# A hybrid decoder layer on eight cores: a shorter block inverse, another order in front of a scan, and the scan without its matrix w

## The chip, the cores and the metric

The kernel runs on the eight cores of one Trainium2 chip. Every core computes the last 64 of the 512 tokens that fall to it by itself; what the last tokens need of earlier ones (keys, values, the state of a recurrence) it computes over its whole window, and the cores exchange nothing. Each core has TensorE (matrix products), VectorE and ScalarE (elementwise work, copies out of the banks), GpSimd (POOL in the profile), and SyncE (SP), whose queue here does little but issue loads. The metric is the device time of the slowest core, in microseconds (us).

## The reference

One layer: a mixer of two branches, cross-attention into 256 memory rows, and a SwiGLU feed-forward net, with a LayerNorm after each. The change touches the first branch, a gated delta rule over chunks, and the order of some work of the second, an attention with a compressed and a window part.

```python
def gated_delta_rule(q, k, v, g, beta):          # per chunk and head
    a_mat = strict_lower((k * beta) @ k.T * decay)
    t_inv = inverse(eye + a_mat)
    u = t_inv @ (v * beta)
    w = t_inv @ (k * beta * exp(gc))
    ...
    def step(state, inp):
        v_new = u_c - w_c @ state
        o_c = q_c @ state + a_c @ v_new
        state = state * exp(gl_c) + k_tail.T @ v_new
```

## The kernel before

**Tiling.** A core takes its window of 512 tokens as four chunks (R = 4) of 128 and four heads (H = 4) of 128. 14 window tiles (`N_WIN`: four of keys, four of values, six for the second branch, kept in `nsaT`) are projected by matmuls in pieces of lower precision (L485 to L487). From the keys and values (`kvT`) come, over the whole window: `ktail` and `kdec` (keys with two decays), `vnat` (values), and `A2T`, the strict triangle per chunk and head (L1408).

**The inverse** of each 128 by 128 unit triangle is made in two ways. Its 16 by 16 blocks on the diagonal are inverted on VectorE (`inverse_of_blocks`): four copies gather quarters (L1421), a transpose lays one block beside the other, sizes 2, 4 and 8 are doubled by product and sum (L1448 to L1451; four pairs of size 2, two of size 4, one of size 8, each by four operations), a second transpose (L1457) and four copies (L1460) lay them back into `Xinv`. POOL copies parts of `A2T` (`A2Todd`, L451) once the last window tile is done. Then three rounds of doubling run on TensorE, each with half products (L708), turns of the odd pieces (L716, copied by VectorE, L1478, and back by ScalarE) and merges (L724), after which VectorE subtracts (`merged`). The result is `Yinv`.

**What lies between.** Ahead of the first merges TensorE turns the second branch's values (L684), does the compression (L693, 64 products with the `cmp` weights), a selection (L739) of its copied result (`hc4`, ScalarE) and a sum of squares (L741). VectorE meanwhile rotates two key tiles (`rope_keys`, L1470 to L1473), runs the convolution of the queries, and ScalarE copies values (L1118) and rows.

**The scan** over the four chunks. First `w` is made for all: kdec times Yinv (L795), copied negated by ScalarE (`wTneg`, L1162). A chunk's corrected values are Yinv times `vnat` (`v_intra`, L811) plus `wTneg` times the state (L832) in one bank; VectorE scales them (`vnew`, L1605), TensorE multiplies with `ktail` (L850, counted by `st_ps`), and VectorE adds the state (L1615). Between them go turns and products of the second branch's probabilities (`turn_probs`, `branch`).

**The order of the loads.** All weights come by SP's queue, L376, in one written order (`STREAM`): window tiles and own projections (win, q, zn, ga, gb), cmp, upb and upa, mix, xq, xk, xv, xo, mostly 1 MiB each, and behind them 24 loads of the first FFN matrices (16 of 1 MiB, 8 of 0.75) and 11 `down` loads. A load needs a slot of 8 KiB per partition. Six slots form a ring, each free when its last reader is done; twelve more (`FRESH`) lie where other tensors lay before, so that SP waits for their last use (the waits from L400 to L420): the kernel holds xq 0 for `kq_ps`, xq 1 for the last product of L795 (`wt_ps`), xq 2 for the third state product (`st_ps`, 3), xq 3 for the fourth `v_ps`. As SP works in order, one load that waits holds all behind it.

## Time and profile before

| | |
|---|---|
| time, median of 3 runs | 349.48 us (349.44 to 349.78) |
| the profiled execution | 348.92 us |
| its span on the slowest core (0) | 347.2 us; the eight cores 342.6 to 347.2 |
| granted clock of TensorE, mean of core 0 | 0.981 |
| TensorE busy | 315.8 us, 91% of the span |
| VectorE, ScalarE, POOL busy | 165.1 (48%), 105.5 (30%), 38.0 us (11%) |
| moved by DMA | 93.96 MB, mean 271 GB/s |

The profile shows one execution on its slowest core. TensorE's share is an average over stages with different limits, and a matmul that waits inside a chain of loads counts as little as one that is late. What ends the span is read from the chain of waits, then stage by stage from the busy times of stretches, and the waits in front of single operations from the timelines. In the rows below "x" is the number of instructions that a row joins, "banks" are TensorE's output banks, and "[4.84 <-ACT hc L1124]" is idle time of the engine just before, with what ended it.

### The profile page before, as it was taken

How to read it: one execution, taken by the hardware profiler on the slowest of the kernel's cores; microseconds unless marked ns; L12 is line 12 of the kernel's file. 1: busy time of each engine (PE TensorE's matmuls, PEld its weight loads, DVE VectorE, ACT ScalarE, POOL GpSimd, SP SyncE). 2: the span in 40 equal slices, each digit the busy share in tenths (PEclk: the TensorE clock that was granted, in tenths of full speed). 3: DMA queues.
4: the chain of work that ended last, by engine and by line, in shares of the span. 5: the costliest groups of instructions: out<-in, count | busy, mean ns of one | idle time of the engine just before them, and what ended most of it. 6: DMA issues, size and time to landing. Idle time of an engine off the chain costs nothing.

```text
span 347.2 us, 4579 instructions; the slowest of 8 cores (342.6 to 347.2 us)
## 1 busy us (share of the span) xinstructions
PE 315.8 (91%) x1886; PEld 193.0 (56%) x1886; DVE 165.1 (48%) x339; ACT 105.5 (30%) x188; POOL 38.0 (11%) x28
## 2 busy tenths in 40 slices
PE   8898999999999999639999998999998999998663
PEld 7667866665776665639798733337953433342110
DVE  1639999986557399978996333001301200020003
ACT  2514438456426104434451400134112200041000
POOL 0002522322205403000200000000000000000000
PEclk9999999999999999967999999999999999999998
DMA  6999560835569294996794999999999999999980
GB/s 109 374 361 333 193 244 1 309 122 194 224 190 341 98 348 149 291 322 238 243 299 146 292 316 331 348 347 345 332 345 332 352 320 321 338 355 344 334 314 32
DMA packets 14357, 93.96 MB, mean 271 GB/s; under 512 B 1600, under 2 KB 2112, under 8 KB 4352
## 3 DMA queue, kind: packets, MB, share of 16 engines
q1 hardware_dynamic: 13680, 89.74, 76.6%
q0 software_dynamic: 656, 3.93, 3.4%
q8 instruction: 15, 0.25, 0.3%
q14 instruction: 6, 0.05, 0.0%
HBM read 93.40 MB, written 0.26 MB: 270 GB/s over the span
## 4 chain that ended last, share of the span: by engine, by line
PE 70%; DVE 13%; DMA 12%; ACT 2%; issue 2%; DVEq 0%; SPq 0%; ACTq 0%
PE banks L514 15%; DMA slot<-ffn_down 9%; PE banks L966 8%; PE banks L485 7%; PE banks L487 6%; PE banks L486 6%; DMA xraw<-xT 3%; PE banks L971 3%; PE banks L918 2%; PE banks L902 2%; PE banks L948 2%; PE banks L724 2%; PE banks L554 1%; DVE diag L1450 1%; PE banks L703 1%
## 5 line engine op out<-in xcount | busy, mean ns | idle before, releaser
L485 PE MATMUL banks<-xh,wlo 128*128 128x512 f32 x112 | 44.8, 400 | 2.5 <-DVE xl L1265 1.4
L486 PE MATMUL banks<-xl,whi 128*128 128x512 f32 x112 | 43.7, 390 | 0.0
L487 PE MATMUL banks<-xh,whi 128*128 128x512 f32 x112 | 43.7, 390 | 0.0
L433 POOL TENSOR_TENSOR wlo<-slot,whi 128x1024 fp32r<-128x1024 f32 x11 | 27.5, 2497 | 69.0 <-ACT whi L1008 69.0
L966 PE MATMUL banks<-slot,xnT 128*64 128x512 f32 x128 | 28.9, 593 | 0.1
L986 PE MATMUL banks<-slot,hT 128*64 128x512 f32 x88 | 20.8, 601 | 8.0 <-DMA slot<-ffn_down 8.0
L1644 DVE BATCH_NORM_STATS2 small<-banks 128x6 f32<-128x512 f32 x3 | 2.1, 700 | 52.8 <-PE banks L986 30.3
L1295 DVE SCALAR_TENSOR_TENSOR kvT<-pads,cst,kvT 128x512 f32<-128x512 f32 x24 | 26.0, 1084 | 0.9
L485 PEld LDWEIGHTS banks<-xh,wlo 128*128 128x128 f32 x112 | 21.0, 188 | 9.7 <-issue 3.0
L487 PEld LDWEIGHTS banks<-xh,whi 128*128 128x128 f32 x112 | 21.0, 188 | 4.6
L486 PEld LDWEIGHTS banks<-xl,whi 128*128 128x128 f32 x112 | 21.0, 188 | 4.1
L514 PE MATMUL banks<-slot,xo 128*64 128x512 f32 x96 | 22.6, 602 | 0.0
L1684 DVE TENSOR_TENSOR hH<-silu_t,banks 128x512 f32<-128x512 f32 (+1 forms) x3 | 1.8, 641 | 37.9 <-PE banks L966 37.3
L986 PEld LDWEIGHTS banks<-slot,hT 128*64 128x64 f32 x88 | 5.6, 136 | 23.1 <-DMA slot<-ffn_down 15.4
L966 PEld LDWEIGHTS banks<-slot,xnT 128*64 128x64 f32 x128 | 9.1, 137 | 16.5 <-issue 16.2
L1008 ACT ACTIVATE whi<-slot 128x1024 fp32r<-128x1024 f32 x14 | 14.7, 1053 | 6.4 <-DMA slot<-stream 6.2
L1197 ACT ACTIVATE small<-small,cst 128x1 f32<-128x1 f32 x3 | 0.9, 294 | 45.7 <-DVE small L1650 45.7
L514 PE MATMUL banks<-slot,yT 128*64 128x512 f32 x64 | 14.2, 595 | 0.2 <-ACT yT L1189 0.2
L1019 ACT ACTIVATE nsaT<-banks 128x512 f32<-128x512 f32 x6 | 3.6, 594 | 31.0 <-PE banks L487 31.0
L1241 ACT ACTIVATE silu_t<-banks 128x512 f32<-128x512 f32 (+1 forms) x3 | 1.6, 560 | 35.3 <-PE banks L966 33.4
L514 PEld LDWEIGHTS banks<-slot,xo 128*64 128x64 f32 x96 | 6.1, 136 | 11.1 <-issue 11.0
L1668 DVE TENSOR_REDUCE small<-banks 128x1 f32<-128x256 f32 x2 | 0.8, 424 | 23.3 <-PE banks L902 23.3
(329 smaller groups left out, 519.3 us busy)
## 6 DMA issues: line engine op xcount, KB each, us to landing
slot<-stream SPq DMA_DIRECT2D x48, 1024.0 KB, 11.0
slot<-ffn_main SPq DMA_DIRECT2D x16, 1024.0 KB, 20.5
slot<-ffn_down SPq DMA_DIRECT2D x11, 1024.0 KB, 31.9
slot<-ffn_rest SPq DMA_DIRECT2D x8, 768.0 KB, 21.7
slot<-stream SPq DMA_DIRECT2D x2, 512.0 KB, 8.2
xraw<-xT SPq DMA_DIRECT2D x2, 512.0 KB, 10.5
mT<-memT POOLq DMA_DIRECT2D x1, 1024.0 KB, 7.9
mN<-memN POOLq DMA_DIRECT2D x1, 1024.0 KB, 7.1
```

Of the source, the lines that this page charges most:

```text
L433: pool.tensor_tensor(wlo[:, n % 2, :], slots[at][:, (n % 2) * KD * P:(n % 2 + 1) * KD * P], whi[:, n % 2, :].bitcast(F32), ALU.subtract).t ...
L485: mm(ps, lo[:, c], xh[:, k, :], start=k == 0, stop=False)
L486: mm(ps, hi[:, c], xl[:, k, :], start=False, stop=False)
L487: last = mm(ps, hi[:, c], xh[:, k, :], start=False, stop=k == KD - 1)
L514: last = mm(pb[bank][head(hf, T), :], lhsT(2 * i + k), w[:, 1024 * k + 512 * hf:1024 * k + 512 * hf + 512], start=i == first and k == 0, s ...
L724: last = mm(pb[h][:, chunk(m)], Yodd[:, h, m, :], Zodd[:, h, m, :, :].rearrange("p g j -> p (g j)"), start=True, stop=True)
L902: last = mm(pb[4 + g][:, 0:ML], qkT[:, k, 2 * g:2 * g + 2, :].rearrange("p h t -> p (h t)"), mT[:, k, :], start=k == 0, stop=k == KD - 1)
L966: last = mm(pb[FF_BANK[i][b]][head(hf, T), :], x, w[:, 1024 * b + 512 * hf:1024 * b + 512 * hf + 512], start=k == 0, stop=k == KD - 1)
L971: last = mm(pb[FF_BANK[u][2]][head(hf, T), 0:FB[2]], x, w[:, 768 * u + 384 * hf:768 * u + 384 * hf + 384], start=k == 0, stop=k == KD - 1)
L986: last = mm(pb[7][head(hf, T), :], hT[:, j, f, :], w[:, 1024 * f + 512 * hf:1024 * f + 512 * hf + 512], start=False, stop=j == JF - 1 and ...
L1008: act.activation(w_buffers(n)[0], slots[SLOT[at]][:, (n % 2) * KD * P:(n % 2 + 1) * KD * P], ACT.Copy).then_inc(w_hi, 1)
L1295: ins = dve.scalar_tensor_tensor(out=kvT[:, n, :], in0=pads[:, n % 4, 13 + tap:13 + tap + S], scalar=vecT[:, c:c + 1], in1=kvT[:, n, :], o ...
```

## The change

Five edits go together.

- **Slots.** `kdec` goes, and its 8 KiB become the slot of zn 0; SP waits for window tile 2 ahead of it. The `FRESH` slots behind are dealt out anew: xq 0 waits for the inverse's last products (`x_ps`, 12), xq 1 lies on the keys (`BT`, which xq 0 had) and waits for the third keys times state (`ks_ps`, 3), xq 2 waits for `st_ps` 3 as before, xq 3 for `r_done` 12, xk 0 for the fourth `v_ps`, and xk 3 comes back into the ring.
- **Window tiles.** The two tiles of rotary keys come first of the six, and VectorE rotates one ahead of the third key tile and one after the decay sums' low parts. The compression's blocks are built after the decay differences.
- **The block inverse.** The quarter copies at both ends are split between ScalarE and VectorE. Sizes 2, 4 and 8 take 7, 7 and 4 operations (16, 8 and 4 before), on tiles padded by one row so that the pairs of a size are reached with one stride; at size 2 each of the three products and sums that come in two pieces is issued without a wait between the pieces.
- **Merges ahead of the compression.** TensorE's order is now: half products, two turns of odd pieces, compression, two more turns, the turns of the values (into other banks), selection, sum of squares, merges. Heads go in the order 2, 3, 0, 1 in the first round, ScalarE's copies follow, and the second round's odd pieces are copied once all heads are merged.
- **No w.** v_new is Yinv times what is left: `v_left` = `vnat` - exp(gc) x (keys times state). TensorE computes keys times state, VectorE four operations per step, TensorE then Yinv times `v_left`.

```diff
-FRESH = {("gb", 3): 6, ("mix", 3): 7, ("xq", 0): 8, ("xq", 1): 9, ("xq", 2): 10, ("xq", 3): 11, ("xk", 0): 12, ("xk", 1): 13,
-         ("xk", 2): 14, ("xk", 3): 15, ("ff", 8): 16, ("ff", 9): 17}
+FRESH = {("zn", 0): 6, ("gb", 3): 7, ("mix", 3): 8, ("xq", 0): 9, ("xq", 1): 10, ("xq", 2): 11, ("xq", 3): 12, ("xk", 0): 13,
+         ("xk", 1): 14, ("xk", 2): 15, ("ff", 8): 16, ("ff", 9): 17}
...
-        SLOT_AT = [RT + 8 * n for n in range(NRING)] + [BT + 8, BT + 16, BT, GT + 32, GT + 16, GT + 24, XT + 8, XT + 16,
+        SLOT_AT = [RT + 8 * n for n in range(NRING)] + [GT + 32, BT + 8, BT + 16, XT + 16, BT, GT + 16, GT + 24, XT + 8,
...
-            loads(("q", 0), ("gb", 3))
+            loads(("q", 0), ("zn", 0))
+            sp.wait_ge(win_ps, 3)
+            loads(("zn", 0), ("gb", 3))
...
+            sp.wait_ge(x_ps, H * len(LEVELS))
+            load(PLACE["xq", 0])
+            sp.wait_ge(ks_ps, R - 1)
             sp.wait_ge(kq_ps, 1)
-            load(PLACE["xq", 0])
-            sp.wait_ge(wt_ps, H)
             load(PLACE["xq", 1])
             sp.wait_ge(st_ps, R - 1)
             load(PLACE["xq", 2])
+            sp.wait_ge(r_done, H * (R - 1))
+            load(PLACE["xq", 3])
             sp.wait_ge(v_ps, R)
-            loads(("xq", 3), ("xk", 2))
+            load(PLACE["xk", 0])
...
             for h in range(H):
                 half_products(0, h)
+            pe.wait_ge(a2_done, H)
+            for k in range(2):
+                turn_odd(0, k, FIRST_ORDER[k])
+            pe.wait_ge(blk_done, 5)
+            for half in range(2):
+                compress(half)
+            for k in (2, 3):
+                pe.wait_ge(own_turned, (1, 3)[k - 2])
+                turn_odd(0, k, FIRST_ORDER[k])
+            pe.wait_ge(own_out, 4)
...
+            pe.wait_ge(vs_done, 2)
...
-                    last = mm(pb[h][:, chunk(c)], kdec[:, h, chunk(c)], Yinv[:, h, chunk(c)], start=True, stop=True)
-                last.then_inc(wt_ps, 1)
...
+            def key_states(c):
+                pe.wait_ge(v_done, 2 * c)
+                for h in range(H):
+                    if h % 2 == 0:
+                        pe.wait_ge(st_done, 2 * (c - 1) + h // 2 + 1)
+                    last = mm(pb[(c + 1) % 2][:, head(h)], kvT[:, h, chunk(c)], state[:, h, :], start=True, stop=True)
+                last.then_inc(ks_ps, 1)
+            def v_news(c):
+                for h in range(H):
+                    if c == 0:
+                        pe.wait_ge(yi_done, 3 * H + h + 1)
+                        left = vnat[:, h, chunk(c)]
+                    else:
+                        pe.wait_ge(r_done, H * (c - 1) + h + 1)
+                        left = v_left[:, h, :]
+                    last = mm(pb[c % 2][:, head(h)], Yinv[:, h, chunk(c)], left, start=True, stop=True)
+                last.then_inc(v_ps, 1)
...
+            v_news(0)
+            pe.wait_ge(cs_p, 2)
...
+            turn_probs(0)
+            states(0)
+            key_states(1)
+            turn_probs(1)
+            v_news(1)
...
+            states(1)
+            key_states(2)
+            branch(0, (0, 1))
+            v_news(2)
+            turn_probs(2)
+            states(2)
+            key_states(3)
+            branch(0, (2, 3))
+            turn_probs(3)
+            v_news(3)
+            branch(1, (0, 1))
...
+            tile_out(11)
+            act.wait_ge(a2_done, H)
+            for a in range(2):
+                out_piece, in_piece = diag_pieces(a)
+                act.activation(out_piece, in_piece, ACT.Copy).then_inc(diag_cut, 1)
+            tile_out(12)
+            act.wait_ge(x_zero, 1)
+            act.wait_ge(diag_back, 1)
+            for a in range(2):
+                out_piece, in_piece = inverse_pieces(a)
+                act.activation(out_piece, in_piece, ACT.Copy).then_inc(blk_inv, 1)
+            tile_out(13)
...
-                act.activation(wTneg[:, h, :], pb[h], ACT.Copy, scale=-1.0).then_inc(wt_done, 1)
...
+            for h in range(H):
+                if h == 2:
+                    rope_keys(0)
                 dve.wait_ge(k_ps, h + 1)
                 ps = units(pb[2 + h % 2])
-                dve.tensor_tensor(units(kdec[:, h, :]), ps, per_unit(egc, h), ALU.mult).then_inc(kn_done, 1)
                 dve.tensor_tensor(units(ktail[:, h, :]), ps, per_unit(etail, h), ALU.mult).then_inc(kn_done, 1)
...
+            rope_keys(1)
...
-            blocks(0)
...
+            blocks(0)
             blocks(1)
...
+                    for i in pieces_of:
+                        ch.do(dve.tensor_tensor(cut(tmp, i), rows(corner(blkA, b, 0), i), columns(corner(blkX, 0, 0), i), ALU.mult))
+                    ch.wait()
+                    ch.link(dve.tensor_reduce(blkZ[:, 0:n * b * b], tmp_rows, AX_X, ALU.add))
+                    for i in pieces_of:
+                        ch.do(dve.tensor_tensor(cut(tmp, i), rows(corner(blkX, b, b), i), columns(z, i), ALU.mult))
+                    ch.wait()
+                    for i in pieces_of:
+                        ch.do(dve.tensor_reduce(cut(corner(blkX, b, 0), i), cut(tmp, i), AX_X, ALU.add))
+                    ch.wait()
...
+                dve.transpose(diag[:, :], diag_t[:, :]).then_inc(diag_back, 1)
                 dve.wait_ge(x_zero, 1)
+                dve.wait_ge(diag_back, 1)
+                for a in (2, 3):
+                    dve.tensor_copy(*inverse_pieces(a)).then_inc(blk_inv, 1)
...
+            for h in FIRST_ORDER:
                 x_odd_copy(4, h)
-            rope_keys(1)
...
-            for h in range(H):
-                merged(0, h)
-                if h:
-                    x_odd_copy(5, h - 1)
-            x_odd_copy(5, H - 1)
+            for k in range(H):
+                merged(0, k, FIRST_ORDER[k])
+            for h in range(H):
+                x_odd_copy(5, h)
...
             for c in range(R):
+                if c:
+                    dve.wait_ge(ks_ps, c)
+                    for h in range(H):
+                        dve.scalar_tensor_tensor(out=v_left[:, h, :], in0=pb[(c + 1) % 2][:, head(h)], scalar=egc[:, c * H + h:c * H + h + 1],
+                                                 in1=vnat[:, h, chunk(c)], op0=ALU.mult, op1=ALU.add).then_inc(r_done, 1)
```

## Rows read from the trace of the kernel before

**Rows 1.** The chain of waits, its last load: start us, us, what.

```profile
307.38 31.92 DMA slot<-ffn_down
```

**Rows 2.** Stretches: us, busy us by engine (count), granted clock, DMA share, GB/s.

```profile
186.00:188.80 2.80, 2.80 (x22) 2.30 (x21) 1.93 (x6) 0.60 (x1) 0.00 (x0) 1.00 0.01 3
192.00:338.00 146.00, 133.41 (x703) 60.83 (x704) 18.15 (x42) 24.54 (x50) 0.00 (x0) 1.00 0.99 334
```

**Rows 3.** SP's loads, two stretches: issue ns, first and last start, landing.

```profile
L376 SPq DMA_DIRECT2D slot<-stream x4: 328/380/438, 188.9 to 192.4; - x4
DMA to landing us min/median/max: 5.4/9.1/13.8
...
L376 SPq DMA_DIRECT2D slot<-stream x4: 328/826/1300, 96.4 to 99.3; - x4
DMA to landing us min/median/max: 6.8/11.4/13.6
```

**Rows 4.** VectorE, POOL: timeline, waits, groups by line (xcount | busy us, mean ns).

```profile
147.48 0.69 DVE L1470 TENSOR_TENSOR rope_w<-nsaT,sinX 64x512 f32<-64x512 f32 x1
...
DVE decay L1394 <- PE banks L597: 5.6, 2, 4.3
...
L1421 DVE COPY diag<-A2T 32x512 f32<-32x512 f32 x4 | 2.6, 642 | 0.1
L1448 DVE TENSOR_TENSOR diag<-blkA,blkX 128x8 f32<-128x8 f32 x4 | 0.7, 168 | 0.1
...
133.73 1.05 DVE L1448 TENSOR_TENSOR diag<-blkA,blkX 128x512 f32<-128x512 f32 x1
135.53 3.31 DVE L1450 TENSOR_TENSOR diag<-blkX,blkZ 128x512 f32<-128x512 f32 x1
...
135.85 2.03 POOL L451 COPY A2Todd<-A2T 128x1024 f32<-128x1024 f32 x2
...
140.42 0.71 DVE L1457 STREAM_TRANSPOSE diag<-diag_t 128x512 f32<-128x512 f32 x1
```

**Rows 5.** A stretch, as rows 2, and timelines of TensorE and ScalarE.

```profile
138.40:144.80 6.40, 6.40 (x172) 5.90 (x171) 6.10 (x11) 3.94 (x8) 0.00 (x0) 1.00 0.98 289
...
148.26 1.09 PE L716 MATMUL banks<-cst,Xodd 128*128 128x128 f32 x8
...
154.19 0.66 PE L739 MATMUL banks<-cst,hc 128*128 128x64 f32 x2 [4.84 <-ACT hc L1124]
...
141.35 1.08 ACT L1118 ACTIVATE vn<-banks 128x512 f32<-128x512 f32 x2
```

**Rows 6.** Both rounds of merges in the chain; stretch around the first.

```profile
155.81 3.43 PE banks L724 x16
163.41 1.84 PE banks L724 x16
...
149.90:160.10 10.20, 5.91 (x38) 5.54 (x40) 7.15 (x20) 5.55 (x12) 0.00 (x0) 0.50 0.98 344
```

**Rows 7.** Before the scan: timelines of TensorE and VectorE, and the stretch.

```profile
175.13 3.73 PE L795 MATMUL banks<-Yinv,kdec 128*128 128x128 f32 x32
...
162.20:179.60 17.40, 17.33 (x158) 14.60 (x158) 16.20 (x52) 7.35 (x19) 2.11 (x4) 1.00 0.71 226
...
179.79 0.76 DVE L1605 TENSOR_TENSOR vnew<-banks,small 128x256 f32<-128x256 f32 x2 [0.19 <-PE banks L811]
```

**Rows 8.** Timeline of a scan step; timeline of a VectorE form.

```profile
180.27 1.16 PE L850 MATMUL banks<-vnew,ktail 128*128 128x128 f32 x8
181.47 0.76 DVE L1615 COPY state<-banks 128x256 f32<-128x256 f32 x2
...
121.00 2.16 DVE L1408 SCALAR_TENSOR_TENSOR A2T<-banks,small,decay 128x128 f32<-128x128 f32 x8 [3.40 <-PE banks L602]
```

**Rows 9.** Stretches on core 7, columns as in rows 2.

```profile
142.00:143.70 1.70, 0.00 (x0) 0.00 (x0) 1.63 (x3) 0.00 (x0) 0.00 (x0) 1.00 0.94 308
144.30:154.50 10.20, 4.83 (x21) 4.28 (x21) 7.70 (x18) 3.85 (x10) 0.00 (x0) 0.50 1.00 312
```

More of the change, by code:

```diff
@@ L678, in _, with compress @@
             last.then_inc(own_turn_ps, 1)
-            pe.wait_ge(a2_done, H)
-            for n in range(2):
-                for c in range(R):
-                    last = turn(pb[2 + n][:, chunk(c)], nsaT[:, 2 + n, chunk(c)], ident)
-                last.then_inc(vs_ps, 1)
-            pe.wait_ge(blk_done, 5)
-            for half in range(2):
+            def compress(half):
                 w = [ring_wait("cmp", 2 * half + n) for n in range(2)]
@@ L732, in _ @@
                 half_products(0, h)
-            for h in range(H):
-                pe.wait_ge(*((own_turned, 1), (own_turned, 3), (vs_done, 1), (vs_done, 2))[h])
-                turn_odd(0, h)
+            pe.wait_ge(a2_done, H)
[8 more added lines that the diff above has]
+            pe.wait_ge(own_out, 4)
+            for n in range(2):
+                for c in range(R):
+                    last = turn(pb[6 + n][:, chunk(c)], nsaT[:, 2 + n, chunk(c)], ident)
+                last.then_inc(vs_ps, 1)
+            pe.wait_ge(vs_done, 2)
             pe.wait_ge(own_out, 4)
@@ L803, in turn_probs, with states @@
                 last.then_inc(pt_ps, 1)
-            def v_intra(c):
-                if c >= 2:
-                    pe.wait_ge(v_done, 2 * (c - 1))
+            def key_states(c):
+                pe.wait_ge(v_done, 2 * c)
                 for h in range(H):
-                    last = mm(pb[c % 2][:, head(h)], Yinv[:, h, chunk(c)], vnat[:, h, chunk(c)],
-                              start=h == 0, stop=c == 0 and h == H - 1)
-                return last
+                    if h % 2 == 0:
[12 more added lines that the diff above has]
+                last.then_inc(v_ps, 1)
+            def states(c):
+                for h in range(H):
+                    if h % 2 == 0:
+                        pe.wait_ge(v_done, 2 * c + h // 2 + 1)
+                    last = mm(pb[2][:, head(h)], ktail[:, h, chunk(c)], vnew[:, h, :], start=True, stop=True)
+                last.then_inc(st_ps, 1)
             ob = pb[4][:, 0:2 * P]
@@ L862, in _ @@
             last.then_inc(o_ps, 1)
-            branch(1, range(R)).then_inc(ob_ps, 1)
+            branch(1, (2, 3)).then_inc(ob_ps, 1)
             pe.wait_ge(osq_done, 2)
@@ L1159, in _ @@
                 score_exp(i)
-            for h in range(H):
-                act.wait_ge(wt_ps, h + 1)
-                act.activation(wTneg[:, h, :], pb[h], ACT.Copy, scale=-1.0).then_inc(wt_done, 1)
             score_exp(3)
@@ new lines, in inverse_of_blocks, with corner @@
+                    tmp = diag[:, 0:n * b * b * b].rearrange("p (q r c k) -> p q r c k", r=b, c=b, k=b)
+                    tmp_rows = diag[:, 0:n * b * b * b].rearrange("p (x k) -> p x k", k=b)
+                    z = blkZ[:, 0:n * b * b].rearrange("p (q r c) -> p q r c", r=b, c=b)
+                    pieces_of = range(min(n, b))
+                    def corner(t, row, col):
+                        at = row * BLK + col
+                        along = t.rearrange("p (q w) -> p q w", q=n)[:, :, at:at + b * BLK]
+                        return along.rearrange("p q (r x) -> p q r x", x=BLK)[:, :, :, 0:b]
@@ new lines, in cut, with rows, columns @@
+                    def cut(m, i):
+                        return m[:, :, i] if b <= n else m[:, i]
+                    def rows(m, i):
+                        if b <= n:
+                            return m[:, :, i, :].unsqueeze(2).to_broadcast([P, n, b, b])
+                        return m[:, i, :, :].unsqueeze(2).to_broadcast([P, b, b, b])
+                    def columns(m, i):
+                        if b <= n:
+                            return m.rearrange("p q k c -> p q c k")
+                        return m[:, i, :, :].rearrange("p k c -> p c k").unsqueeze(1).to_broadcast([P, b, b, b])
```

195 lines of the change are left out of this document (76 added, 119 removed).

## The prediction

> **What bounds the kernel now.** I read the chain of work that ended last from its end. Its last long piece belongs to no engine: from 307.4 to 339.3 us it is one weight load, the last of the second FFN matrix, 32 us under way [rows 1]. All weight loads are issued in one order by one queue (SP), so the stretches by DMA share come next: from 192 to 338 us the DMA engines are busy 0.99 of the time at 334 GB/s; just before, from 186 to 188.8, they idle at 0.01 [rows 2]. So two things set the end: the moment after which loads never run dry again, and the bytes still to come then. The moment is the issue of xq 2 at 188.9 [rows 3], which SP holds until the third state product of the scan (`st_ps`, L850) is done. I call it the gate. Behind it stand 47 MiB: 14 loads of the stream, 27 of 1 MiB and 8 of 0.75 MiB for the FFN. The first four have landed at 192.4 + 13.8 = 206.2, which is 17.3 us after the gate [rows 3]; the other 43 MiB take 339.3 - 206.2 = 133.1 us, 3.095 us each. After the last landing come 7.9 us of the 347.2 us span. Every part of the change lies ahead of the gate, so a microsecond saved counts only if it moves the gate, and a MiB moved across the gate counts 3.1 us.
>
> **Loads and slots.** kdec's 8 KiB become the slot of zn 0, so that the ring runs one load deeper early on; but the keys (kvT) are now read until the scan's last keys times state, and the slot in their place, which takes xq 1, opens only then. The gate becomes xq 1 at `ks_ps` 3, with 48 MiB behind it instead of 47. xq 1 and xq 2 are then issued together, xq 3 and xk 0 one to two microseconds later, so the first four land sooner than now: the run of four gb loads into an idle queue needed 99.3 + 13.6 - 96.4 = 16.5 us; the least possible is the shortest landing of the four at the gate, 5.4, and three more at 3.1: 14.7 [rows 3]. I take the middle, 15.6, since two of four start at once. Last landing: gate + 15.6 + 44 x 3.095 = gate + 151.8 (150.9 to 152.7), against gate + 150.4 now. So the gate must come 1.4 us earlier merely to break even, at 187.5. The added wait on `win_ps` 3 holds zn 0, and zn 1 and win 4 behind it on SP, until tile 2 is done; their readers come several window tiles later, so I cost it at nothing. If that cover were gone, at most one load time, 3.1 us, would show.
>
> **Rotary keys first.** Each rotation is four VectorE operations of 0.69 us [rows 4], 2.8 us, twice, off VectorE's path after the block inverse. They go into waits which VectorE has for TensorE ahead of the third key tile and of the decay sums; the latter has one of 4.3 us [rows 4]. The compression blocks slide behind the decay differences. Cost nothing; without that cover 2.8 us each.
>
> **The block inverse.** The two copies handed to ScalarE save half of four in 2.6 us at either end, 1.3 each [rows 4]. At size 2 sixteen linked operations of about 0.2 us (0.17 and the link) [rows 4] become seven, three pairs of them not linked: 3.2 us go to 1.1 to 1.5. Size 4 goes from eight to seven: at most 0.5. At size 8 the second product took 3.31 us where its twin of the same form took 1.05; it overlaps two POOL copies at 135.85 to 137.88 [rows 4]. POOL waits there for the last window tile, so its copies stay, and VectorE reaches this product some 4 us before them: 2.2 saved. The inverse's last transpose, which now ends at 141.1 [rows 4], ends 1.3 + 2.0 + 0.4 + 2.2 = 5.9 earlier, at 135.2, and even if the copies back then wait for POOL, the blocks stand at about 138.7, when TensorE is about to ask for them.
>
> **Merges ahead of the compression.** TensorE arrives at 138.4, as now, and is full until 144.8 [rows 5] with turns, compression and most of the half products. Then it waits: for the odd pieces, and, 4.84 us long, until 154.19 for the compressed rows [rows 5], which ScalarE copies only behind VectorE's second rotation and q convolution. With the inverse and both rotations out of the way it does all this in one piece: 6.4 us, five remaining half products 0.3, eight odd turns 1.09 [rows 5], so 146.3. ScalarE's two copies of the values, 1.08 us [rows 5], now come last and follow the two groups of turns: 0.7 more, 147.0. (Its order before them, tile 13 and the own rows, starts at about 136.3, behind the copies back, instead of 134.9, and is through by 144.) Selection and sum of squares, 1.62 us at half clock from 154.19 to 155.81, I take as 0.85 at full clock; the merges as 1.84, what the second round takes at 163.41, against 3.43 for the first round now, in a stretch where the clock is granted at 0.50 [rows 6]. The first round ends at 149.7 instead of 159.24: 9.5 us saved. The odd copies no longer interleave with the corrections: 0.6 lost.
>
> **No w.** The products with kdec, 3.73 us of TensorE, and four ScalarE copies go [rows 7]. But TensorE's end is not what the scan waits for: from 162.2 to 179.6 VectorE is busy 16.2 of 17.4 us, and the first scan operation on VectorE (L1605, 179.79) waited only 0.19 for TensorE [rows 7]. The masks, maxima and probabilities of the scores in front of it stay. So the 3.73 us are worth 0.2. The first vnew comes at 149.7 + (179.79 - 159.24) + 0.6 - 0.2 = 170.6.
>
> **The scan's step.** Now a step is 3.5 us, with TensorE full. Its serial part stays: vnew, 0.48 later the states product, its end at +1.64, the state at +1.68 [rows 8]. New is what follows in series. Keys times state starts with the first half state, +2.15, and has the eight matmuls of L850, 1.16: +3.3. Four VectorE operations of the form of L1408 (2.16 us for eight, 0.27 each) [rows 8] end at +4.5; the inverse times the rest cannot end before +5.0; the next vnew starts at +5.1. I count 5.1 and, with a branch product in front of the last one, 5.2. The gate is two steps and 3.3 us after the first vnew: 13.6, where it now is 188.9 - 179.8 = 9.1. Gate: 170.6 + 13.6 = 184.2.
>
> **A hole in front of the scan.** By today's times TensorE would begin the first product of the scan at 175.1, where the products with kdec stand [rows 7], end it 1.2 later, and stand until 179.8 with two short groups of turns: 3.5 us. On core 7 the engine stood idle from 142.0 to 143.7, and at 144.3 the granted clock was 0.50, and stayed so for 10 us [rows 9]; on core 0 the same befell it in this kernel's other hole [rows 6]. I expect the half level (1.2 GHz) to meet the first step. Its price by the two rounds of merges is (3.43 - 1.84)/2 = 0.8 per eight matmuls: two such groups in series, four turns and the tail of the next product, 0.8 + 0.8 + 0.4 + 0.3 = 2.3. The dense work after keys times state should bring the clock back. Gate: 186.5; last landing 338.3, 1.0 earlier than now. The profiled execution took 348.92 with a span of 347.2, and the median of the runs is 349.48; on the median this is **348.5**.
>
> The Trainium skill, "TensorE: Matmul & The Clock Gate", section "HAM oscillation", warns of one long wait of the engine between pieces of work. By that, two groups of turns would keep the clock up, and the time would be that of the first rival. Core 7's row, a hole of 1.7 us, speaks against it; no row shows a hole with turns in it.
>
> **Rivals.** *The clock holds.* Then the gate is 184.2, the last landing 336.0, 3.3 earlier: **346.2**. For it: the hole is broken up, and the scan runs at full clock now. Against it: core 7. *The clock stays half through the scan.* Each step waits for TensorE more than now, and with branch products and turns between its products the second step loses 3.1, the last part 1.6: gate 184.2 + 2.3 + 3.1 + 1.6 = 191.2, last landing 343.0, 3.7 later: **353.2**, slower. It decides from the point where the loss passes 187.5 - 184.2 = 3.3 us, the first step and a third of the second. Against it: the stretch after the first keys times state has work queued without a wait. *The inverse slips into POOL's copies.* Its last transpose has 0.6 us to spare; past that it waits for 137.88, and ScalarE with tile 13, the own rows and TensorE's turns behind it: 2.8 more, on the forecast **351.3**. The skill's "SBUF — State Buffer", "Who interferes with whom", gives the shared ports to whichever instruction starts first, so only a late start would be hit; the product of size 8 had started 0.3 us before POOL's copy and waited all the same [rows 4], so I give it a chance of its own. *The load stays hidden:* that TensorE becomes the bound is excluded by 32 us in which it only follows the loads [rows 1].
>
> **How the numbers follow.** Forecast 0.46 (347.5 to 349.9: startup and the clock's return), clock holds 0.28, half clock throughout 0.14, inverse slips 0.08, the rest of no named kind 0.04. About 0.2%, 0.7 us, is what a measurement tells from no change. Faster: 0.28 and 0.26 of the forecast's 0.46, 0.54. Same: 0.15 of it and the rest, 0.19. Slower: 0.05 of it, 0.14 and 0.08, 0.27. Both signs hold much; the range from the lower end of the holding clock to near the half clock is 345.7 to 352.2, the forecast's own 347.5 to 349.9.
>
> **What would show it.** Last first-level merge near 149.7, first vnew near 170.6, and steps of 5 us. Granted clock between 168 and 180. DMA idle until xq 1 is issued together with xq 2, then 0.99 to the end; last landing 151.8 after that issue. If the loads run dry again later, or are issued before the scan ends, the working is wrong at its root.

## The result, and the profile after

| | before | after |
|---|---|---|
| median | 349.63 us (349.44 to 350.24, 4 runs) | 354.94 us (353.13 to 355.89, 4 runs) |
| ratio, 95% interval | | 1.0143 (1.0099 to 1.0186) |
| profiled execution, span of its slowest core | 348.92, 347.2 (core 0) | 353.13, 351.4 (core 6) |
| spans of the eight cores | 342.6 to 347.2 | 342.9 to 351.4 |

The kernel is 1.4% slower. In some executions of any of these kernels the cores of one die show a lower granted clock and take some per cent longer; the ratios of this document leave such executions out, the medians below do not. The spans per core of the kernel after, with the mean granted clock, show that the best core is as fast as ever and the others spread:

```profile
core 0: 349.3 us, clock 0.988
core 1: 342.9 us, clock 0.996
...
core 6: 351.4 us, clock 0.978
```

Three readings go along the path of the prediction. First the loads (the issues of SP on core 0, as [rows 3], and three stretches of core 0, columns as in [rows 2]):

```profile
L392 SPq DMA_DIRECT2D slot<-stream x4: 327/380/944, 189.7 to 191.9; - x4
DMA to landing us min/median/max: 6.6/11.1/14.8
```

```profile
187.00:189.60 2.60, 1.99 (x17) 1.83 (x17) 1.50 (x6) 0.31 (x1) 0.00 (x0) 1.00 0.00 0
192.00:338.00 146.00, 132.00 (x693) 58.91 (x691) 18.45 (x43) 23.52 (x49) 0.00 (x0) 1.00 1.00 339
173.50:180.40 6.90, 5.61 (x24) 5.28 (x25) 4.21 (x14) 2.15 (x5) 0.00 (x0) 0.51 0.77 303
```

The gate is xq 1, issued with xq 2 at 189.7, and behind it the DMA engines are busy to the end, as forecast; in front of it they idle. The last load lands at 341.4, 151.7 after the gate: forecast 151.8. So the loss lies ahead of the gate, which was forecast at 186.5. The third stretch is the first step of the scan, at half clock.

Second, the block inverse on core 0 (timelines of VectorE, then ScalarE; answers to [rows 4]):

```profile
128.21 0.27 DVE L1509 TENSOR_TENSOR diag<-blkA,blkX 128x16 f32<-128x16 f32 x2
...
132.80 1.14 DVE L1513 TENSOR_TENSOR diag<-blkX,blkZ 128x512 f32<-128x512 f32 x1
...
135.52 0.71 DVE L1523 STREAM_TRANSPOSE diag<-diag_t 128x512 f32<-128x512 f32 x1
136.33 2.78 DVE L1527 COPY Xinv<-diag 32x512 f32<-32x512 f32 x2
...
136.32 2.22 ACT L1139 ACTIVATE Xinv<-diag 32x512 f32<-32x512 f32 x2 [8.27 <-DVE diag L1523]
138.57 0.60 ACT L1053 ACTIVATE nsaT<-banks 128x512 f32<-128x512 f32 x1
```

Size 2 takes 1.1 us (128.2 to 129.3), the product of size 8 that took 3.31 takes 1.14. But ScalarE needs 1.1 us for a quarter copy where VectorE needs 0.65, so its two copies back end at 138.5, and tile 13, which ScalarE copied at 134.9 before, comes behind them.

Third, TensorE between the window and the first merges, on core 0 and on core 6 (answers to [rows 5, 6]):

```profile
139.69 0.52 PE L695 MATMUL banks<-cst,qraw 128*128 128x128 f32 x3 [1.11 <-ACT qraw L1144]
...
142.35 3.69 PE L709 MATMUL banks<-slot,blk 128*32 128x128 f32 x127
147.68 0.30 PE L709 MATMUL banks<-slot,blk 128*32 128x128 f32 x1 [1.64 <-issue]
...
150.93 1.95 PE L740 MATMUL banks<-Zodd,Yodd 128*128 128x128 f32 x16
```

```profile
141.01 3.69 PE L709 MATMUL banks<-slot,blk 128*32 128x128 f32 x127
147.71 0.30 PE L709 MATMUL banks<-slot,blk 128*32 128x128 f32 x1 [3.01 <-issue]
...
152.60 3.15 PE L740 MATMUL banks<-Zodd,Yodd 128*128 128x128 f32 x16
```

After 127 of the 128 records of the compression TensorE stands still for 1.64 us, 3.01 on core 6, with no engine and no load named: the profile says only "issue". Every core has this idle time at this place, of 1.1 to 3.0 us, and between TensorE's products it is the only one over 0.3 us that the profile lays to "issue". The merges end at 152.9 on core 0 and at 155.8 on core 6, whose clock fell at 148.3; forecast 149.7.

### The profile page after: what moved, and what is told of

The parts are those of the page before. It is cut to its first block, busy times and chain, and to the rows that moved or that the text cites. A ratio compares the mean times of both kernels' runs of the same rounds, so it can differ in the third digit from the quotient of the medians.

```text
span 351.4 us, 4516 instructions; the slowest of 8 cores (342.9 to 351.4 us)
## 1 busy us (share of the span) xinstructions
PE 317.6 (90%) x1854; PEld 190.6 (54%) x1854; DVE 163.9 (47%) x334; ACT 108.4 (31%) x188; POOL 38.7 (11%) x28
## 4 chain that ended last, share of the span: by engine, by line
PE 63%; DMA 20%; DVE 11%; ACT 4%; issue 2%; DVEq 0%; SPq 0%; ACTq 0%
PE banks L536 14%; DMA slot<-ffn_down 9%; DMA slot<-ffn_rest 8%; PE banks L507 7%; PE banks L509 6%; PE banks L508 6%; DMA xraw<-xT 2%; PE banks L952 2%; PE banks L1000 2%; PE banks L936 2%; PE banks L982 2%; PE banks L576 1%; PE banks L740 1%; PE banks L835 1%; PE banks L709 1%
## 5 line engine op out<-in xcount | busy, mean ns | idle before, releaser
L1020 PE MATMUL banks<-slot,hT 128*64 128x512 f32 x88 | 22.7, 645 | 7.1 <-DMA slot<-ffn_down 7.1
L1020 PEld LDWEIGHTS banks<-slot,hT 128*64 128x64 f32 x88 | 5.9, 143 | 23.8 <-DMA slot<-ffn_down 15.9
L1005 PE MATMUL banks<-slot,xnT 128*64 128x384 f32 x64 | 11.7, 488 | 0.2 <-DMA slot<-ffn_rest 0.2
```

Of the source, the lines that this page charges most:

```text
L1005: last = mm(pb[FF_BANK[u][2]][head(hf, T), 0:FB[2]], x, w[:, 768 * u + 384 * hf:768 * u + 384 * hf + 384], start=k == 0, stop=k == KD - 1)
L1020: last = mm(pb[7][head(hf, T), :], hT[:, j, f, :], w[:, 1024 * f + 512 * hf:1024 * f + 512 * hf + 512], start=False, stop=j == JF - 1 and ...
```

## The experiments

The runs of one group shared a chip and were timed against the kernel before on it (group medians 349.7 to 352.8 us), so ratios are compared. Where a time per core is given, it is read from the same rows on each core of the profiled execution; means are over the eight cores.

| run | ratio to before (95%) | median us |
|---|---|---|
| changed kernel, again | 1.0133 (1.0095 to 1.0171) | 354.75 |
| front as changed, scan with w | 0.9858 (0.9814 to 0.9903) | 346.09 |
| scan without w alone | 1.0300 (1.0253 to 1.0347) | 360.83 |
| warm-up of 49 x 64 columns | 1.0374 (1.0327 to 1.0421) | 364.21 |
| warm-up of 9 x 512 columns | 1.0044 (1.0025 to 1.0063) | 354.73 |
| the same in the kernel before | 1.0017 (0.9997 to 1.0036) | 350.99 |
| no loads during the compression | 1.0067 (1.0044 to 1.0091) | 352.24 |
| ScalarE's copies back later | 1.0167 (1.0139 to 1.0196) | 359.28 |
| slots dealt out anew | 1.0016 (0.9984 to 1.0049) | 351.37 |
| fillers in front of the scan | 1.0090 (1.0061 to 1.0120) | 353.86 |
| all repairs, without w | 0.9846 (0.9820 to 0.9871) | 347.85 |
| with w, 9 x 512 | 0.9829 (0.9800 to 0.9858), 0.9835 (0.9807 to 0.9864) | 344.19, 344.24 |
| with w, 9 x 512, copies back later | 0.9793 (0.9769 to 0.9817), 0.9800 (0.9774 to 0.9825) | 345.95, 342.22 |

### The two halves of the change apart

The new front with the old scan:

```diff
-            v_news(0)
...
+                    last = mm(pb[h][:, chunk(c)], kdec[:, h, chunk(c)], Yinv[:, h, chunk(c)], start=True, stop=True)
+                last.then_inc(wt_ps, 1)
...
+            pe.wait_ge(wt_done, 1)
+            v_intra(0).then_inc(v_ps, 1)
```

> The changed kernel with w, kdec, the scan, the slots and the load order of before; the block inverse, the rotary keys and the merges ahead of the compression stay as changed. Theory 1 (the front gains, the scan without w loses): the last first-level merge stays at 152.9 us on core 0, 6.3 earlier than before, the first vnew comes near 174.2, a step takes 3.5 us, the third state product ends 9.1 us after the first vnew, at 183.3, and the last load lands 150.4 later, at 333.7: about 343.4 us for an execution, 10 less than the changed kernel's profiled 353.1. Theory 2 (the front's gain is spent before the scan, on VectorE or on the clock, and the scan is not to blame): the third state product ends no earlier than 187.5 and the time is 348 to 350, as before.

And the old front with the new scan, its slots and its order of loads:

```diff
-        kdec = reg("kdec", [P, H, S], GT + 32)
...
+                    last = mm(pb[(c + 1) % 2][:, head(h)], kvT[:, h, chunk(c)], state[:, h, :], start=True, stop=True)
+                last.then_inc(ks_ps, 1)
```

> The kernel before with the last edit alone: no kdec and no w, keys times state in the scan, and the slots dealt out as in the changed kernel; block inverse, key tiles and merges stay as before. Theory 1 (the scan without w is what loses, by itself): the first vnew at 179.6 us on core 0 as before, steps of 5.2, the first one longer on the cores whose clock falls in the hole ahead of it, the third keys times state at 193 to 195.6, and 48 MiB behind it: 354.5 to 357, 1.5 to 2.2% above before. Theory 2 (it loses only together with the new front): within 0.5% of before.

Measured: 0.9858 and 1.0300. Their product is 1.0154, inside the interval of the whole change: the two halves add up, and only the half with the scan and its slots loses, by 3.0% where 1.5 to 2.2 was expected. With the new front, VectorE's timeline on core 0 has two vnew 3.52 us apart, as before, the first 4.0 earlier than [rows 7]:

```profile
175.75 0.76 DVE L1642 TENSOR_TENSOR vnew<-banks,small 128x256 f32<-128x256 f32 x2 [0.19 <-PE banks L834]
...
179.27 0.76 DVE L1642 TENSOR_TENSOR vnew<-banks,small 128x256 f32<-128x256 f32 x2 [0.36 <-PE banks L855]
```

It is less early than the 174.2 expected: this front, too, lost 0.9 to 3.5 us in the compression, and six cores fell to half clock there; the profiled execution took 346.7 us where 343.4 was expected. With the new scan alone the first vnew stands where it stood (mean over the cores 178.16, before 178.18), so the 3.73 us of products that go bring nothing, as forecast. The gate comes 6.4 us later in the mean (193.7 against 187.3; the forecast's own terms, 13.6 + 2.3 - 9.1 - 0.2, give 6.6), the last landing 9.4 (346.7 against 337.3; the terms give 8.0). One stretch of core 0, its first step at half clock:

```profile
177.40:184.20 6.80, 5.67 (x25) 5.34 (x26) 4.09 (x13) 2.15 (x5) 0.00 (x0) 0.50 0.56 175
```

### What the stall is

The kernel before has the same stall, of 3.15 us, in the middle of its half products (TensorE's timeline on core 0):

```profile
143.81 1.03 PE L708 MATMUL banks<-Xinv,A2Todd 128*64 128x64 f32 x27
147.99 0.34 PE L708 MATMUL banks<-Xinv,A2Todd 128*64 128x64 f32 x5 [3.15 <-issue]
```

Other work, other weights, another bank; what the two places share is that 842 matmul records of TensorE stand ahead of them (a product in float32 leaves two). And in both a packet of the queue that the page calls "instruction" (15 of them, 0.25 MB, in the whole span) arrives while TensorE stands. Here is core 0 of the kernel after from 145.0 to 146.4 (packets, MB, share):

```profile
q8 instruction: 1, 0.02, 4.4%
```

The packet ends at 146.3, and TensorE goes on 1.4 us later. The idea that follows: TensorE's program comes in pieces, and the next one is late. Four runs test it. First, 32 more products at the very start, each of a quarter of the columns:

```diff
-            for _ in range(17):
-                mm(pb[7][:, 0:256], zeros[:, 0:P], zeros[:, :], start=True, stop=True)
+            for _ in range(49):
+                mm(pb[7][:, 0:64], zeros[:, 0:P], zeros[:, 0:64], start=True, stop=True)
```

> The changed kernel with 49 warm-up products of 64 columns in place of 17 of 256: about as long, but 32 products more ahead of everything else. Theory 1: the 1.64 us stall of TensorE ahead of the last product of the compression (3.01 on core 6) is the fetch of the next piece of its program, since it stands at the 842nd matmul of the trace in both kernels, where different work stands; it moves 64 matmul records forward, into the middle of the compression, with work enough ahead to hide it. Compression without a gap over 0.3 us, first-level merges 1.6 earlier on core 0 (151.3), core 6 without a fall of the granted clock at 148: 351.0 to 351.5 for the slowest core, median about 352. Theory 2: the stall belongs to the compression's own data (a weight, a bank): it stays ahead of the same product at 1.1 to 3.0 us, and the time at 353 to 355.

The time was a miss: 364.2 us. The warm-up on core 1, with 49 products and then in the kernel after:

```profile
1.27 21.17 PE L630 MATMUL banks<-zeros 128*128 128x64 f32 x98 [1.27 <-DVE zeros L1294]
...
153.33 3.70 PE L709 MATMUL banks<-slot,blk 128*32 128x128 f32 x128
```

```profile
1.26 9.74 PE L630 MATMUL banks<-zeros 128*128 128x256 f32 x34 [1.26 <-DVE zeros L1294]
```

It took 21.2 us instead of 9.7, and the first record of the full granted clock (2.4 GHz) comes at 24 to 27 us on the cores, not at 5 to 7.5. The turns of the own rows came 11.7 us later in the mean. But the stall is gone: the compression is one row of 128 on all eight cores, and from the first turn of the own rows to the last merge each of them takes 11.66 us, against 12.7 to 17.4 in the kernel after. So the second try takes products away:

```diff
+            for _ in range(9):
+                mm(pb[7], zeros[:, 0:P], zeros[:, :], start=True, stop=True)
```

> The changed kernel with 9 warm-up products of 512 columns in place of 17 of 256: about as long, at the same clock, but eight products (16 matmul records) fewer ahead of everything else. Theory 1 (the stall is the fetch of the next piece of the program, bound to a place in it): the place moves 16 records later, out of the compression and into the turns behind it, which already hold a wait of 0.74 us; the compression runs without a gap, the merges end 1.1 to 3.0 us earlier on every core, no core falls to half clock at 146 to 155, and the falls between 171 and 182 stay: median about 353. Theory 2 (the stall belongs to the compression's own data): it stays at 1.1 to 3.0 us and the time at 354.9.

Again 11.66 us on all eight cores, and no core at half clock between 146 and 155; core 6, for the 3.01 us case:

```profile
140.10 3.70 PE L709 MATMUL banks<-slot,blk 128*32 128x128 f32 x128
```

The ratio falls to 1.0044. The same edit in the kernel before:

> The kernel before with 9 warm-up products of 512 columns in place of 17 of 256, so that TensorE's stall in its half products moves as in the changed kernel. Theory 1 (in the kernel before it is covered by the later wait for the compressed rows, so it showed in the trace and cost nothing): the stall is gone from the half products, the merges still start near 155.6 on core 0, and the time is within 0.3% of before. Theory 2 (it cost there too): 1 to 3 us less.

Theory 1 held, 1.0017. The half products of core 0 are one row. Behind them TensorE now waits 2.03 us for the odd pieces (VectorE, L1479), and then for what it waited for before, the compressed rows:

```profile
143.86 1.15 PE L708 MATMUL banks<-Xinv,A2Todd 128*64 128x64 f32 x32
...
154.24 0.76 PE L739 MATMUL banks<-cst,hc 128*128 128x64 f32 x2 [5.44 <-ACT hc L1124]
```

Then why is the piece late? TensorE does the compression in 3.7 us while weights load. Holding six loads back until it is done:

```diff
-            loads(("gb", 3), ("mix", 3))
+            loads(("gb", 3), ("upa", 0))
             sp.wait_ge(vs_ps, 2)
-            load(PLACE["mix", 3])
+            loads(("upa", 0), ("xq", 0))
```

> The changed kernel with SP waiting for the values' turns (vs_ps 2) in front of upa 0 instead of mix 3, so that no weight load is under way while TensorE does the half products and the compression; the six loads that are held fit into the idle time of the DMA engines before 168 us. Theory 1 (the fetch of the program queues behind the weight loads): the stall in the compression falls to 0.5 us or less on every core, and the time to about 1.004 of before, as where the stall was moved. Theory 2 (the fetch is late by itself, because 256 short instructions are done faster than the next 256 arrive): 1 to 3 us as now, and 1.013 of before or more.

The stall is gone on all eight cores (11.66 us once more), and the ratio is 1.0067. The stretch around the compression on core 0, first in the kernel after and then here, with the compression's row:

```profile
138.00:146.00 8.00, 6.89 (x174) 5.59 (x170) 4.96 (x14) 7.23 (x14) 0.03 (x1) 1.00 0.91 307
```

```profile
138.00:146.00 8.00, 6.89 (x177) 6.06 (x176) 4.97 (x15) 7.20 (x15) 0.00 (x0) 1.00 0.01 2
...
141.91 3.70 PE L709 MATMUL banks<-slot,blk 128*32 128x128 f32 x128
```

DMA share 0.91 there, 0.01 here, the same work otherwise. The piece now comes with the compression's first product: on core 0 the product starts at 141.91 and the packet at 141.93, where in the kernel after they start at 142.35 and 145.28. Over the eight cores its packet starts 0.2 us before to 0.5 us behind that product, against 2.5 to 4.5 us behind it. The packet itself takes 0.9 to 1.0 us there and 1.0 to 1.4 here, so its transfer is not what is slow. Core 0 here, from 141.9 to 143.2:

```profile
q8 instruction: 1, 0.02, 5.8%
```

So the piece starts late only while weights load. That it stands in a queue behind them is the plain reading; when it was asked for, no trace shows. Last, ScalarE's order, which keeps the own rows waiting 1.1 us:

```diff
             tile_out(12)
-            act.wait_ge(x_zero, 1)
-            act.wait_ge(diag_back, 1)
...
             act.activation(znraw[:, :], pb[5], ACT.Copy).then_inc(own_out, 1)
+            act.wait_ge(x_zero, 1)
+            act.wait_ge(diag_back, 1)
```

> The changed kernel with ScalarE's two copies back of the block inverse placed behind the copies of tile 13 and of the own rows, instead of ahead of them. Theory 1 (the own rows' turns, and TensorE behind them, are late by ScalarE's order): the turns of the own rows start without the 1.1 us wait, the half products then wait for the inverse until about 139.3 on core 0, and the merges end 1.2 earlier: median 353.7. Theory 2 (TensorE gets nothing from arriving earlier, because the stall in the compression grows by as much): the stall at 2.3 to 4.2 us, and 354.9.

Theory 2: the own rows start without a wait, and the stall grows; 3.0 to 4.6 us over the cores, all of which then fall to half clock. TensorE came earlier to a piece of program that did not: on core 0 its packet starts at 145.28 in both kernels. Core 0 here:

```profile
137.97 0.55 PE L695 MATMUL banks<-cst,qraw 128*128 128x128 f32 x3
...
140.55 3.69 PE L709 MATMUL banks<-slot,blk 128*32 128x128 f32 x127
147.54 0.42 PE L709 MATMUL banks<-slot,blk 128*32 128x128 f32 x1 [3.29 <-issue]
```

The changed kernel once more, beside other runs:

> The changed kernel itself once more, beside the other runs of this group on one chip: 1.010 to 1.019 times before, a stall of 1.1 to 3.0 us in the compression on every core, longer where the own rows arrive earlier.

The ratio is 1.0133, the stalls 0.48 to 3.77 us, and the last landing of a core follows them: 334.9 on the core with 0.48, 347.3 on the one with 3.77. That they are longer where the own rows arrive earlier did not hold within this execution: the two cores' rows start at 138.2 and 138.5.

### What the scan costs

The keys' place for a later load, and the gate back at the third state product:

```diff
-        SLOT_AT = [RT + 8 * n for n in range(NRING)] + [GT + 32, BT + 8, BT + 16, XT + 16, BT, GT + 16, GT + 24, XT + 8,
+        SLOT_AT = [RT + 8 * n for n in range(NRING)] + [BT + 8, BT + 16, GT + 32, XT + 16, GT + 16, GT + 24, BT, XT + 8,
```

> The changed kernel with the slots dealt out anew: zn 0 goes back into the ring, xq 0 takes the 8 KiB that kdec left, xq 1 the place that needs x_ps 12, and the keys' place goes to xk 0. SP then stops last for the third state product (st_ps 3) in front of xq 2, with 47 MiB behind it, instead of for the third keys times state in front of xq 1 with 48. Theory 1 (the end is that issue plus a fixed time): on core 0 the issue comes at 187.9 for the clock of the profiled execution, the last landing 150.4 later, 3.1 us before the changed kernel's 341.4: about 350.0 for the profiled execution and 351.8 for the median. Theory 2 (the ring's depth early on is worth as much as the place of the keys): the window stage comes later by up to 3 us and the time stays at 353 to 355.

351.37 against 354.94, 3.6 less, where 3.1 was expected; the ratio falls by 1.3 points. The size agrees with theory 1, its fixed time does not: on core 0 the issue came at 187.7, near the 187.9 expected, but the last load landed 152.3 later, not 150.4, and over the cores 148.9 to 152.8. SP's issues from xq 2 on, core 0:

```profile
L392 SPq DMA_DIRECT2D slot<-stream x4: 328/328/359, 187.7 to 191.6; - x4
DMA to landing us min/median/max: 5.9/9.2/13.3
```

The fillers, products that only keep TensorE at work:

```diff
+            def keep_warm(n):
+                for _ in range(n):
+                    mm(pb[2][:, 0:256], ident, cst[:, 0:256], start=True, stop=True)
             v_news(0)
+            keep_warm(4)
...
             turn_probs(0)
+            keep_warm(4)
             states(0)
```

> The changed kernel with four products of 256 columns of constants after the first product of the scan and four after the first turns of probabilities, into a bank that nobody reads: they fill the two holes of 1.2 us in which TensorE waits at 170.4 and 173.0. Theory 1 (the granted clock falls to half because of these holes): no core has a granted clock of 0.5 between 165 and 190, the first step takes 5.2 us instead of 7.35, the gate on core 0 comes at 187.3, and the slowest core gains about 2.4 us: median about 352.5; core 6 keeps its fall at 148, behind the stall of the compression. Theory 2 (the fall is owed to something ahead of the holes, or the fillers get in the way): half clock from 173 to 180 as now, and 353 to 356.

No core is at half clock between 165 and 190, and every first step takes 5.45 us; core 0:

```profile
170.00:180.00 10.00, 9.30 (x60) 7.79 (x58) 8.39 (x27) 2.96 (x7) 0.00 (x0) 1.00 0.99 306
```

Two steps in the kernel after show the price. Core 0, whose clock fell at 173.5:

```profile
173.71 0.76 DVE L1656 TENSOR_TENSOR vnew<-banks,small 128x256 f32<-128x256 f32 x2
...
174.19 2.08 PE L854 MATMUL banks<-vnew,ktail 128*128 128x128 f32 x8 [1.20 <-DVE vnew L1656]
...
176.87 2.04 PE L835 MATMUL banks<-state,kvT 128*128 128x128 f32 x8 [0.61 <-DVE state L1666]
...
179.02 1.12 DVE L1649 SCALAR_TENSOR_TENSOR v_left<-banks,small,vnat 128x128 f32<-128x128 f32 x4 [1.24 <-PE banks L835]
...
181.06 0.76 DVE L1656 TENSOR_TENSOR vnew<-banks,small 128x256 f32<-128x256 f32 x2 [0.91 <-PE banks L847]
```

Core 1, whose clock held, from its first state product on (its vnew started at 170.93):

```profile
171.41 1.16 PE L854 MATMUL banks<-vnew,ktail 128*128 128x128 f32 x8 [1.20 <-DVE vnew L1656]
...
173.18 1.13 PE L835 MATMUL banks<-state,kvT 128*128 128x128 f32 x8 [0.61 <-DVE state L1666]
...
174.42 1.13 DVE L1649 SCALAR_TENSOR_TENSOR v_left<-banks,small,vnat 128x128 f32<-128x128 f32 x4 [0.32 <-PE banks L835]
...
176.12 0.76 DVE L1656 TENSOR_TENSOR vnew<-banks,small 128x256 f32<-128x256 f32 x2 [0.58 <-PE banks L847]
```

The same eight products take 2.08 and 1.16 us, the step 7.35 and 5.19. From the first vnew to the end of the third keys times state core 0 needs 15.9 us, core 1 13.8, and with the fillers core 0 needs 14.1. But the median fell by 1.1 us and the ratio by 0.5 points (1.9 us of 350), where 2.4 us was expected: core 6 and others still had the stall, and the last load landed 151.5 to 155.2 us behind the gate instead of 150.2 to 152.6. In the second execution of the changed kernel, on the chip of this run, that time was 150.0 to 154.1 on cores 0 to 3 without fillers, so most of the difference need not be theirs; why it varies was not tried.

### Versions with the repairs

These take the edits above together, without and with w.

> The changed kernel without w, with all four repairs: the keys' place for xk 0, the fillers in front of the scan, 9 warm-up products of 512 columns, and ScalarE's copies back behind the own rows. Theory 1: first vnew near 171.3 on core 0, steps of 5.2 at full clock, third state product at 183.6, last landing 150.5 to 152 later, 334 to 336: median 344 to 346, which is faster than before and 2.5 to 3 us behind the kernel with w and the same front, the price of the longer step. Theory 2: the fillers and the early loads give nothing, 348 or more.

> The kernel with w, with the front as changed, and with both repairs of the front: 9 warm-up products of 512 columns, and ScalarE's copies back behind the own rows. Theory 1: own rows' turns to the end of the first merges takes about 12 us on every core, as in the run with 32 products more (11.7), so the first vnew comes near 171.6 on core 0, the third state product ends at 180.7, 47 MiB behind it take 150.5: last landing 331.2, median about 341.5, against 346.1 without the repairs. Theory 2 (once the loads start earlier on all cores they share a limit, and the last landing follows less than the gate): half of that, 343.5 to 344.5.

On one chip 0.9846 without w and 0.9793 with it: the scan without w can be brought below before, as theory 1 had it, and still costs half a per cent. Steps without w are 5.45, 5.2 and 5.6 us at full clock, with w 3.5, 3.5 and 4.7. With w the gate came at 180.4 in the mean, as theory 1 had it, but the last load landed 152.5 to 155.5 later. By the ratio the gain is about half of theory 1's (0.9858 to 0.9793), as in theory 2; but theory 2's cause, a limit that the cores share, is not shown: the same kernel on another chip (0.9800) had the last load 149.0 to 152.6 behind a gate at 180.0. Whether ScalarE's order matters once the stall is gone:

> The kernel with w, the front as changed and the 9 warm-up products, with ScalarE's copies back where the change put them, ahead of tile 13 and the own rows. Theory 1 (without the stall, ScalarE's order is worth the 1.1 us that it keeps the own rows waiting): own rows' turns 1.1 later than in the run with both repairs, and 0.3% more than its 0.979 of before. Theory 2 (the half products wait for the inverse in either order): no difference, 0.977 to 0.981.

> The kernel with w, the front as changed, 9 warm-up products of 512 columns, and ScalarE's copies back behind the own rows, beside the next on one chip. Theory 1 (ScalarE's order counts once the stall is gone): 1.0 to 1.3 us less than the next. Theory 2 (the half products wait for the inverse in either order, and another wait takes the gain): within 0.5 us of the next.

> The kernel with w, the front as changed and 9 warm-up products of 512 columns, ScalarE's order as in the change: 0.980 to 0.986 of before, as on the chip of its first run.

The first of these gave 0.9829, theory 1's 0.3% more, but on another chip than the 0.979. In the last two, on one chip, the own rows start 1.1 us earlier with the later copies (137.2 against 138.3 in the mean), but the merges end at 149.8 and 149.9 and the gate comes at 180.0 and 180.1. On six of the eight cores TensorE, now earlier, meets the late piece of program at its new place, inside the selection, for 0.4 to 1.2 us; core 2:

```profile
146.12 0.32 PE L762 MATMUL banks<-cst,hc 128*128 128x64 f32 x1 [1.10 <-ACT vn L1167]
147.64 0.27 PE L762 MATMUL banks<-cst,hc 128*128 128x64 f32 x1 [1.19 <-issue]
```

So up to the gate the traces show theory 2. The medians differ by 2.0 us all the same, and the ratios by 0.35 points in both pairs of runs, with intervals that overlap. Of the 3.3 us between the two profiled executions 2.1 come behind the last landing: with the copies as changed, the slowest core (5) waits 3.1 us for a load of the second FFN matrix, is at half clock from 330.4 to 337.2, and ends 10.0 us after the landing where the other's slowest ends 7.9. Whether ScalarE's order has a part in that stays open. Either version beats both kernels: the best is 342.22 us against 349.74 of before, 2.0% less.

## Why the prediction was wrong

Forecast 348.5, measured 354.94: 6.4 us. On the profiled execution the forecast was 347.9. Core 0's last landing came 3.1 us later than forecast (341.4 against 338.3), which makes 351.0; core 6 landed 2.1 later still, 353.1; and the median lies 1.8 above this execution.

- **"TensorE arrives at 138.4, as now", and then: "it waits: for the odd pieces".** This step failed. The wait of 3.15 us behind the full stretch of [rows 5] was no wait for odd pieces; it was the late piece of program, which the kernel before hid behind the odd pieces and the compressed rows and the new order laid bare. It cost 0.5 to 3.8 us per core in two executions of the changed kernel, and on four of these sixteen cores the clock behind it. With it moved, or with no loads beside it, own rows to last merge take 11.66 us; the forecast's 138.4 to 149.7 is 11.3 (its terms up to the odd turns add up to 146.2, not 146.3). The Trainium skill's "Runtime: NRT & Kernel Launch", section "Instruction fetch mechanics", says that an engine's program is fetched in 16 KiB blocks ahead of time and that crossing from one to the next is mostly hidden. The size agrees (0.25 MB in 15 packets); here it was not hidden. The prediction has this idle time among its own rows: core 7 of the kernel before, idle from 142.0 to 143.7 [rows 9], stands at the same place, and its timeline says what ended it:

```profile
143.74 0.34 PE L708 MATMUL banks<-Xinv,A2Todd 128*64 128x64 f32 x5 [1.74 <-issue]
```

- **"Its order before them ... starts at about 136.3, behind the copies back, instead of 134.9".** It started at 138.57: a copy on ScalarE was priced at VectorE's duration. The own rows started 1.3 late. "1.3 each" for the split copies was wrong: at the front, for the same reason, VectorE's transpose came only 0.1 us earlier, and at the back VectorE's own two copies, 1.31 at the front, took 2.78 beside POOL's copies (136.0 to 138.0), against 2.59 for four before. The rest of the inverse was right: size 2 at 1.1, no overlap of the size 8 product with POOL, blocks at 139.1 for 138.7.
- **From the first merges on, the sum held.** First merges to first vnew 20.8 (forecast 20.9), the removed w worth nothing, first vnew to gate 15.9 (15.9, with the half level in the first step), gate to last landing 151.7 (151.8). That the last agrees to 0.1 is luck: it is 150.2 to 152.6 over the cores, and 150.0 to 154.1 on cores 0 to 3 of the second execution. The clock fell between 171 and 179, in the hole or just behind it, on six of eight cores; on cores 1 and 7 it held, so neither the forecast nor the first rival, the clock that holds, came true on all.
- **Core 0 stood for the slowest core.** In the kernel before the stall is covered, the last landings lie within 4.6 us, and core 0 ended last. In the kernel after they lie 8.6 us apart, and which core is last changes from run to run. A term that differs per core by 3 us enters the slowest of eight near its upper end; the prediction put it at zero, and its range ended at 352.2.
- **The rivals.** Half clock through the scan came on no core (the stretches at 0.5 are 3.4 and 6.8 us), and the inverse did not slip; the slower outcome came by a mechanism that none of them had.

## What to carry to other kernels

Idle time that a profile lays to "issue" is a cost of its own, hidden only as long as something else is later: before moving work together, look at what stands in front of each row that is expected to close up. Price a step that moves to another engine by that engine's rows. And where the slowest of several cores counts, take the spread of each term into the sum, not one core's value; here the two halves of the change, at 0.986 and 1.030 of before, were worth separating first.

## What the hardware showed that was not expected

TensorE stalled 0.5 to 4.6 us for a 16 KiB piece of its own program while weight loads kept the DMA engines at 0.9 and it ran through 128 short matmul records in 3.7 us; without loads beside it the same passage has no gap. The place is fixed by the number of instructions ahead of it, so taking eight products from the warm-up, some 130 us earlier, moved it, and that alone took the ratio from 1.013 to 1.004. And with 98 warm-up records of 64 columns the first full granted clock came at 24 to 27 us, where with 34 of 256 columns it came at 5 to 7.5.
